# Sliding-window attention in batches of two query blocks with a lag of one batch, inside a decoder trunk

### What does this kernel compute?

```python
def swa_sink_mixer(x, k2, v2, w_q, b_q, sinks, w_out, b_out):
    q = (x @ w_q + b_q).reshape(Bsz, nb, BLK, KVH_B, GRP_B, DH_B)
    s = jnp.einsum('bnqkgd,bnpkd->bnkgqp', q, k2).astype(jnp.float32) * (DH_B ** -0.5)
    i = jnp.arange(BLK)[:, None]
    j = jnp.arange(2 * BLK)[None, :]
    rel = i + BLK - j
    band = (rel >= 0) & (rel < WINDOW)
    valid = band[None] & ((jnp.arange(nb) > 0)[:, None, None] | (j >= BLK)[None])
    s = jnp.where(valid[None, :, None, None], s, -jnp.inf)
    sk = sinks.astype(jnp.float32).reshape(KVH_B, GRP_B)[None, None, :, :, None, None]
    mx = jnp.maximum(jnp.max(s, axis=-1, keepdims=True), sk)
    p = jnp.exp(s - mx)
    p = p / (jnp.sum(p, axis=-1, keepdims=True) + jnp.exp(sk - mx))
    o = jnp.einsum('bnkgqp,bnpkd->bnqkgd', p.astype(v2.dtype), v2)
    return o.reshape(Bsz, S, NH_B * DH_B) @ w_out + b_out
```

### What was edited?

Two neighbouring query blocks of a pair form a batch (32 batches instead of 64 steps), and every operation of the softmax takes the four (head, block) tiles of a batch at once, but for the exponentials, of which there are four of 129 columns. In batch r TensorE issues the scores of r, the transposes of r-1, some steps of the query projection (now half a row block's columns at a time, three products each, spread over 29 batches), and the values of r-1. VectorE does the masks of r-1, then merge, maximum and, behind the exponentials, the scaling of r. ScalarE does the copy, the output copy of r-2 and the exponentials of r. Scores alternate between two pairs of PSUM banks, transposes take one bank and the outputs one. The exponentials are written in place over the merged scores; the masked probabilities of the block before move into a slot of the weight ring, so that the ring's order for the last query units changes and one weight form for the layer behind is loaded after the last values. `keep_le` is the mask of the merge; `stream_hi` and `stream_lo` prepare the first item behind the attention.

```diff
@@ -141,7 +145,7 @@
             base, turn = base + RING * turn, 0
         self.base, self.turn = base, turn
         self.n = base + RING * turn
-        self.slot = (base + 5) % RING
+        self.slot = QUERY_SLOT[base - FIRST_QUERY] if base >= FIRST_QUERY else (base + 5) % RING
         self.raw = base % RAW
         self.in_loop = not isinstance(turn, int)
...
@@ -165,7 +169,21 @@
     ATT_SCALE = float(DH_B) ** -0.5
     PAIRS = NH_B // 2
     HEAD_ROWS = 2 * NH_A - 1
-    STEPS = PAIRS * TT
+    BATCHES = PAIRS * TT // 2
+    OF_PAIR = TT // 2
+    QUERY_STEPS = [(u, half, k) for u in range(1, PAIRS) for half in range(2) for k in range(KT)]
+    def query_done(r):
+        return QUERY_AHEAD + (len(QUERY_STEPS) - QUERY_AHEAD) * min(r + 1, BATCHES - 3) // (BATCHES - 3)
+    def query_steps(r):
+        return QUERY_STEPS[0 if r < 0 else query_done(r - 1):query_done(r)]
+    for u in range(1, PAIRS):
+        for half in range(2):
+            assert query_done(OF_PAIR * u - 2 + 2 * half) >= QUERY_STEPS.index((u, half, KT - 1)) + 1
     U_GATES = 0
...
@@ -421,10 +440,10 @@
         kTb = at("kT_b", [P, S], o_T)
         vb = at("v_b", [P, TT, P], o_T + TILE)
-        PTc = at("probsT_cur", [P, 2, 2, P], o_T + 2 * TILE)
-        PTp = at("probsT_prev", [P, 2, 2, P], o_T + 2 * TILE + 2048)
-        Sm = at("S_merged", [P, 2, 2, P + 1], o_T + 3 * TILE)
-        Pr = at("probs", [P, 2, 2, P + 1], o_T + 3 * TILE + 2080)
+        PTc = at("probsT_cur", [P, 2, 4, P], o_T + 2 * TILE)
+        PTp = at("probsT_prev", [P, 2, 4, P], o_ring + 3 * TILE)
+        Sm = at("S_merged", [P, 2, 4, P + 1], o_T + 3 * TILE)
+        assert o_T + 3 * TILE + 2 * 4 * (P + 1) * 4 <= o_C
         vT = at("vT_b", [P, S], o_R + 7 * TILE)
         key_raw = at("key_w_raw", [P, 1024], o_T + TILE)
         key_hi = at("key_w_hi", [P, 1024], o_T + 3 * TILE, F32R)
...
@@ -910,10 +929,14 @@
                 load_stream(runs[1][i])
             sp.wait_ge(lo_ready, UNITS)
             sp.wait_ge(*x_free[1])
+            over_probs = (run_rows[1][0], NQ - 1)
             for q in range(NQ):
                 for r in run_rows[1][0:2]:
-                    load_form(sp, r, q)
+                    if (r, q) != over_probs:
+                        load_form(sp, r, q)
             store_oT(6)
+            sp.wait_ge(oT_ready, BATCHES)
+            load_form(sp, *over_probs)
             store_oT(7)
             run(1)
             sp.wait_ge(out_stored, 16 * TT)
...
@@ -1192,7 +1215,9 @@
                     return
                 act.wait_ge(unit_gained, u.n + 1)
-                if u.in_loop or u.n >= RING:
+                if u.base > U_Q + LEAD:
+                    act.wait_ge(unit_begun, u.n - RING + 3)
+                elif u.in_loop or u.n >= RING:
                     act.wait_ge(unit_begun, u.n - RING + 2)
                 act.activation(unit_hi(u), unit_raw(u), ACT.Copy).then_inc(hi_ready, 1)
...
@@ -1542,52 +1567,55 @@
                 write_hi(Unit(U_KV + j))
             uses.stage(BANK_012)
             uses.stage(BANK_45)
-            def query_out(u, b0, K, k):
-                for half in range(2):
-                    act.wait_ge(bank_full[b0 + half], K[b0 + half] + k + 1)
-                    if half == 0 and u == PAIRS - 1:
-                        act.wait_ge(bout_added, TT)
-                    act.activation(yT[:, u, half * 512:(half + 1) * 512], ps[:, b0 + half, :], ACT.Identity,
-                                   bias=bq[:, 1, u:u + 1], scale=ATT_SCALE).then_inc(bank_free[b0 + half], 1)
+            def query_half(u, half, b, full):
+                act.wait_ge(bank_full[b], full)
+                if u == PAIRS - 1 and half == 0:
+                    act.wait_ge(bout_added, TT)
+                act.activation(yT[:, u, half * 512:(half + 1) * 512], ps[:, b, :], ACT.Identity,
+                               bias=bq[:, 1, u:u + 1], scale=ATT_SCALE).then_inc(bank_free[b], 1)
             write_hi(Unit(U_Q) + LEAD)
-            write_hi(Unit(U_Q + 1) + LEAD)
             act.wait_ge(bq_scaled, 1)
-            query_out(0, 6, uses.stage(BANK_67), 0)
+            K = uses.stage(BANK_67)
+            for half in range(2):
+                query_half(0, half, 6 + half, K[6 + half] + 1)
             uses.stage(BANK_45)
             Kq = uses.stage({0: PAIRS - 1, 1: PAIRS - 1})
-            for s in range(STEPS + 4):
-                u, n = divmod(s, TT)
-                if 0 <= s - (STEPS - 5) < NQ:
-                    stream_hi(runs[1][0], s - (STEPS - 5))
-                if s < STEPS:
-                    if n == 0 and 0 < u < PAIRS - 1:
-                        write_hi(Unit(U_Q + u + 1) + LEAD)
-                    if n == TT - 1 and u + 1 < PAIRS:
-                        query_out(u + 1, 0, Kq, u)
-                    if s >= 2:
-                        act.wait_ge(probs_ready, s - 1)
-                    if n < 2:
-                        act.activation(Sm[:, s % 2, :, P], sink[:, u::PAIRS], ACT.Copy).then_inc(sink_set, 1)
-                    if n > 0:
-                        act.wait_ge(scores_ready, s + 1)
-                        act.activation(Sm[:, s % 2, :, 0:P], ps[:, 2:4, 0:P], ACT.Copy).then_inc(prev_copied, 1)
-                e = s - 1
-                if 0 <= e < STEPS:
-                    act.wait_ge(negmax_ready, e + 1)
-                    if e >= 2:
-                        act.wait_ge(probsT_ready, e - 1)
-                    for a in range(2):
-                        m = act.activation(Pr[:, e % 2, a], Sm[:, e % 2, a], ACT.Exp, bias=st[:, e % 4, 0, a:a + 1],
-                                           accum_out=st[:, e % 4, 1, a:a + 1])
-                    m.then_inc(probs_ready, 1)
-                e = s - 4
-                if 0 <= e < STEPS:
+            for r in range(BATCHES + 2):
+                u, m = divmod(r, OF_PAIR)
+                if r < BATCHES:
+                    if r >= 2:
+                        act.wait_ge(probsT_ready, r - 1)
+                    act.activation(Sm[:, r % 2, :, P].rearrange("p (a i) -> p a i", a=2),
+                                   sink[:, u::PAIRS].unsqueeze(2).to_broadcast([P, 2, 2]), ACT.Copy).then_inc(sink_set, 1)
+                    act.wait_ge(scores_ready, r + 1)
+                    s0 = 2 + 2 * (r % 2)
+                    first = int(m == 0)
+                    act.activation(Sm[:, r % 2, first::1 + first, 0:P],
+                                   ps[:, s0:s0 + 2, :].rearrange("p a (i c) -> p (a i) c", i=2)[:, first::1 + first, 0:P],
+                                   ACT.Copy).then_inc(prev_copied, 1)
+                    if m == 0 and 0 < u < PAIRS - LEAD:
+                        write_hi(Unit(U_Q + u) + LEAD)
+                    for v, half, k in query_steps(r - 1) if r else ():
+                        if k == KT - 1:
+                            query_half(v, half, half, Kq[half] + v)
+                e = r - 2
+                if 0 <= e < BATCHES:
                     act.wait_ge(oT_ready, e + 1)
-                    act.activation(yT[:, e // TT, (e % TT) * P:(e % TT + 1) * P], ps[:, 6 + e % 2, 0:P], ACT.Copy
-                                   ).then_inc(oT_copied, 1)
+                    ue, me = divmod(e, OF_PAIR)
+                    act.activation(yT[:, ue, 2 * me * P:2 * (me + 1) * P], ps[:, 7, 0:2 * P],
+                                   ACT.Copy).then_inc(oT_copied, 1)
+                if r < BATCHES:
+                    act.wait_ge(negmax_ready, r + 1)
+                    for j in range(4):
+                        act_j = act.activation(Sm[:, r % 2, j], Sm[:, r % 2, j], ACT.Exp, bias=st[:, r % 4, 0, j:j + 1],
+                                               accum_out=st[:, r % 4, 1, j:j + 1])
+                    act_j.then_inc(probs_ready, 1)
+                for q in range(NQ):
+                    if r == BATCHES - 2 + q // 2:
+                        stream_hi(runs[1][0], q)
             run(1)
...
@@ -2053,49 +2081,51 @@
                 dve.wait_ge(bank_full[4 + j], K[4 + j] + 1)
                 dve.tensor_copy(vb[:, 4 * j:4 * j + 4, :], ps[:, 4 + j, :].rearrange("p (c n) -> p c n", c=4)
                                 ).then_inc(bank_free[4 + j], 1)
-                write_lo(Unit(U_Q + j) + LEAD)
+                if j == 0:
+                    write_lo(Unit(U_Q) + LEAD)
             uses.stage({0: PAIRS - 1, 1: PAIRS - 1})
-            le = keep_le[:].bitcast(U32).unsqueeze(1).to_broadcast([P, 2, P])
-            cur = keepT_cur[:].unsqueeze(1).to_broadcast([P, 2, P])
-            prv = keepT_prev[:].unsqueeze(1).to_broadcast([P, 2, P])
-            for s in range(STEPS + 3):
-                u, n = divmod(s, TT)
-                if s in (STEPS - 3, STEPS, STEPS + 2):
-                    stream_lo(runs[1][0], {STEPS - 3: 0, STEPS: 3, STEPS + 2: 6}[s])
-                if s < STEPS:
-                    if n == 0 and 0 < u < PAIRS - 1:
-                        write_lo(Unit(U_Q + u + 1) + LEAD)
-                    if n == 0:
```

(171 more changed lines are left out.)

### What did one profiled run look like?

How to read it: one execution, slowest core, us unless ns; L and a number is a source line. 1 busy time by engine, 2 the same in 40 slices (tenths; PEclk the granted TensorE clock), 3 DMA queues, 4 the chain that set the end, 5 groups by cost and what they waited for, 6 DMA issues and landing times.

```text
span 2072.7 us, 29248 instructions
## 1 busy us (share of the span) xinstructions
PE 2019.2 (97%) x9992; PEld 1660.2 (80%) x9992; DVE 1349.9 (65%) x1929; ACT 925.3 (45%) x1951; POOL 1211.6 (58%) x1058
## 2 busy tenths in 40 slices
PE   7899999999999999999999999899999999999998
PEld 6788989878888888888878666588788888888886
DVE  7654652668777777464665677768776676645567
ACT  6444343365545545432344444536545444432233
POOL 5532520664888988565664111264888797756565
PEclk9999999999999999999999999999999999999999
DMA  5655545843777787795844000564567667688673
GB/s 154 194 189 181 184 156 203 304 133 122 254 234 258 238 255 244 252 393 169 269 136 85 28 22 22 203 213 122 176 231 251 226 229 249 213 306 313 203 257 139
DMA packets 295431, 415.03 MB, mean 200 GB/s; under 512 B 40040, under 2 KB 218232, under 8 KB 295296
## 3 DMA queue, kind: packets, MB, share of 16 engines
q1 hardware_dynamic: 260752, 307.87, 45.3%
q10 hardware_dynamic: 33120, 100.68, 13.5%
q0 software_dynamic: 1424, 4.77, 0.8%
HBM read 259.09 MB, written 154.17 MB: 199 GB/s over the span
## 4 chain that ended last, share of the span: by engine, by line
PE 86%; DVE 7%; ACT 3%; issue 2%; DMA 1%; POOL 0%; SPq 0%; ACTq 0%; DVEq 0%; POOLq 0%
PE ps L2216 21%; PE ps L2218 21%; PE ps L2217 21%; PE ps L2119 8%; PE ps L2121 4%; PE ps L2480 1%; PE ps L2339 1%; PE ps L2340 1%; PE ps L2336 1%; PE ps L2271 1%; PE ps L2509 1%; DVE mats L1652 1%; PE ps L2499 1%; DVE forms L1750 1%; PE ps L2385 1%
## 5 line engine op out<-in xcount | busy, mean ns | idle before, releaser
L2216 PE MATMUL ps<-forms,mats 128*128 128x512 f32 x2016 | 789.6, 392 | 5.5 <-ACT part L1302 2.3
L2218 PE MATMUL ps<-forms,mats 128*128 128x512 f32 x2016 | 785.9, 390 | 0.0
L2217 PE MATMUL ps<-forms,mats 128*128 128x512 f32 x2016 | 785.8, 390 | 0.0
L1007 POOL TENSOR_TENSOR mats<-sum_a,mats 128x256 fp32r<-128x256 f32 (+2 forms) x384 | 405.6, 1061 | 365.4 <-ACT mats L1241 364.4
L2216 PEld LDWEIGHTS ps<-forms,mats 128*128 128x128 f32 x2016 | 379.4, 188 | 90.8 <-issue 10.2
L2218 PEld LDWEIGHTS ps<-forms,mats 128*128 128x128 f32 x2016 | 379.3, 188 | 79.2
L2217 PEld LDWEIGHTS ps<-forms,mats 128*128 128x128 f32 x2016 | 379.5, 188 | 77.6
L1675 DVE TENSOR_TENSOR X<-ps,X 128x512 f32<-128x512 f32 x390 | 268.4, 690 | 218.4 <-PE ps L2218 216.1
L1241 ACT ACTIVATE mats<-sum_a 128x256 fp32r<-128x256 f32 (+2 forms) x392 | 201.6, 516 | 324.0 <-PE ps L2218 306.7
L1652 DVE TENSOR_TENSOR mats<-stream_raw,mats 128x256 fp32r<-128x256 f32 (+2 forms) x302 | 277.1, 919 | 18.7 <-ACT mats L1241 18.0
L1241 ACT ACTIVATE mats<-stream_raw 128x256 fp32r<-128x256 f32 (+2 forms) x302 | 156.6, 519 | 249.6 <-PE ps L2218 246.1
(11 more groups left out here) (230 smaller groups left out, 2696.2 us busy)
## 6 DMA issues: line engine op xcount, KB each, us to landing
forms<-scratch_forms ACTq DMA_DIRECT2D x182, 512.0 KB, 5.4
scratch_forms<-prep_forms SPq DMA_DIRECT2D x161, 512.0 KB, 3.5
stream_raw<-in_w_gate_up_dram SPq DMA_DIRECT2D x88, 512.0 KB, 5.4
scratch_forms<-head_forms SPq DMA_DIRECT2D x49, 512.0 KB, 2.6
scratch_hidden<-hidden SPq DMA_DIRECT2D x84, 256.0 KB, 5.5
prep_raw<-in_w_down_dram SPq DMA_DIRECT2D x38, 512.0 KB, 5.7
stream_raw<-scratch_hidden SPq DMA_DIRECT2D x32, 512.0 KB, 4.6
forms<-scratch_forms SPq DMA_DIRECT2D x28, 512.0 KB, 8.1
```

What stands on the lines that cost most here:

```text
L1007: pool.tensor_tensor(blocks(m[:, q, 1, :], it.width), stream_source(it, q), blocks(m[:, q, 0, :].bitcast(F32), it.width), ALU.subtract).th ...
L2216: mm(dst, ah, bh, start=OPENS[q] and k == 0, stop=False, skip_group_check=True)
L2217: mm(dst, ah, bl, start=False, stop=False, skip_group_check=True)
L2218: m = mm(dst, al, bh, start=False, stop=k == w - 1, skip_group_check=True)
```

### How long did it take before?

| | before |
|---|---|
| median of 3 runs | 2073.29 us (2072.57 to 2074.59) |
| span of the profiled execution | 2072.7 us |
| TensorE matmul busy | 2019.2 us (97%) |
| VectorE busy | 1349.9 us (65%) |
| ScalarE busy | 925.3 us (45%) |
| GpSimd busy | 1211.6 us (58%) |
| chain that ended last: TensorE, VectorE, ScalarE | 86%, 7%, 3% |
| granted TensorE clock, 1147 to 1160 us, 1160 to 1312 us, 1312 to 1340 us | 0.87, 1.00, 0.88 |

### What was expected?

A loop of dependent work through the engines was to bound attention: fill 5.9, 31 turns 187.6, blankings 2.1, end 3.6, together 199.2 us against 191.25; with 2 us for the clock about +10 us: 2083 us, range 2074 to 2091.

### Faster or slower?

Slower: a run takes 1.0% more time than it did.

With the change the kernel takes 2094.79 us (median of 4 runs, 2091.32 to 2096.36) against 2073.79 us before (median of 4): a ratio of 1.0102, 95% interval 1.0087 to 1.0116. It is 21.0 us slower.

What follows compares the result with a forecast made beforehand.

Steps and rivals of the forecast that it cites:

- A loop of dependent work sets the pace of the new order: Attention: transposes, masks, merge, maximum, exponentials, reciprocal, scaling were to take 6.05 us a turn, against TensorE's about 5.7 us.
- No operation beyond the loop's own would lengthen it: Attention: the 6.05 us turn summed TensorE, VectorE and ScalarE operations and about 0.15 us of semaphores, nothing for GpSimd.
- 31 equal turns: Attention after a first fill of 5.9 us: 31 turns of 6.05 us were to make 187.6 us.
- seven blankings: At a pair's start in the attention, on the loop: 2.1 us in all.
- the allowance for the clock: Near the attention's end TensorE idles more, so its clock may fall: 2 us more.
- TensorE's own work for a batch is 5.7 us: Attention batches with projection: about 5.7 us of TensorE work each; half of that in the last three batches.
- The forecast's case for a faster kernel: Loop turns under 5.6 us, TensorE stays the bound at 5.7 us a batch: attention about 186, kernel 2068 us; chance 0.08.
- The last batches show the loop in full, and the clock falls near the end: Last three batches: TensorE's work halves, all the loop's length shows; more idling may lower the clock, 2 us more.
- From the last transposes to the first product behind the attention: End of the attention: last masks, values and copy were to take 3.6 us.

### Why was the prediction right in its direction and too small?

The forecast was a slowdown of 10 us to 2083 us, at most 2091; measured are 21 us, 2094.79. The main cause is the one that it named, a loop of dependent work of 6.05 us for each batch; what it missed is that GpSimd's additions of the output bias hold up an operation on that loop, some 9 us. Its parts:

- *A loop of dependent work sets the pace of the new order.* Right, and the main cause of the slowdown. In the changed kernel the transposes of one batch lead through VectorE's masks of it, merge and maximum of the next batch, four exponentials, reciprocal and scaling to the next transposes: 6.05 us in the trace, forecast 6.05, while TensorE waits 0.75 to 1.25 us in an undisturbed turn of mid attention. With VectorE's masks alone put behind merge and maximum, the kernel took 2071.83 us, 23 us less, on the same batches, some 14 of them by the shorter loop and some 9 because the scalings then met no addition of GpSimd; with the scores issued one batch earlier besides, 2049.97 us, and TensorE was busy for 130.00 of 130 us.
- *No operation beyond the loop's own would lengthen it.* This is the step that failed. The sum held 31 equal turns and seven blankings and nothing for GpSimd, whose eight additions of the output bias start when a batch's scores are ready, one for every third batch. Four of them were running when VectorE's scaling was issued, which then took 2.30 to 2.77 us instead of 0.69: 7.1 us, all of it on the loop, and 1.7 us more in the turns behind two of them, where TensorE's granted clock was 0.82 and 0.78. With the additions started behind the scalings the attention took 200.60 us instead of 209.55, and the kernel 2088.03 us. The forecast had 201.2 us for the attention, the allowance for the clock included. The kernel before has one such meeting of full length, a scaling of 2.58 us against a median of 0.43 in its 64 steps; two more scalings come near an addition's end and take 0.57 and 0.56 us. That sign was passed over:

```profile
1151.70 2.37 POOL L1175 TENSOR_TENSOR X<-X,b_out_row 128x1024 f32<-128x1024 f32 x1 [5.25 <-PE ps L2480]
```

```profile
1151.77 2.58 DVE L2097 TENSOR_TENSOR probs<-probs,softmax_cols 128x256 f32<-128x256 f32 x1
```

- The Trainium skill says this beforehand ("SBUF — State Buffer", the section "SBUF: two separate sides"): a VectorE operation with two SBUF inputs and a GpSimd operation that reads SBUF exclude each other, and whichever starts first holds the port for its whole length. The traces agree in both orders: a scaling issued behind an addition's start ended 0.54 to 0.55 us after the addition did, four times, and an addition issued 0.09 us behind a scaling took 2.85 us, not 2.34.
- *TensorE's own work for a batch is 5.7 us.* Too large: with no wait left it is 5.42 us with four projection half steps (twelve products), and the turns average 5.05 us (31 in 156.54 us, from the first scaling to the last). Two steps of the kernel before took 6.06 us for as many products. The forecast's case for a faster kernel, in which TensorE stays the bound, gave 2068 us; with both orders changed the kernel took 2050. The batch as such is a gain, the order of the work around it the loss.
- *The last batches show the loop in full, and the clock falls near the end.* Right: the turns behind the last projection are 6.03 to 6.05 us long, TensorE waits 1.97, 0.37 and 2.21 us in them ahead of the transposes, and its granted clock from 1334 to 1358 us is 0.75. From the last transposes to the first product behind the attention it took 5.03 us and not 3.6; how much of this is the clock was not taken apart. The blankings cost 0.4 us each and not 0.3.
- About 3 us of the measured difference lie ahead of the attention. Its start scatters from 1144.0 to 1148.3 us over the profiles of the changed kernel and its variants, whose code is the same up to there; no forecast could hold it. With the 8.4 us by which the attention itself was longer than forecast (209.55 against 201.2 us) it makes nearly the whole error of 11.8 us. Of the 8.4 us, 7.1 are the four long scalings.

### What carries over to other kernels?

Before operations are merged to save hand-overs, write down the loop that goes through all engines once, from an operation to the same operation of the next turn, in each engine's program order, and compare its length with the busiest engine's work for a turn; fewer stages in flight may cost more than the hand-overs give. Where the loop is longer, look first for work in it that merely stands ahead in an in-order engine: here moving two masks by two places was worth 23 us, of which some 9 came from scalings that no longer met GpSimd's additions, and moving the scores by one 22 more. And once a loop sets the pace, an engine that can hold up an operation on it is on the path too, however rarely it works: here eight additions cost 9 us.

### What did the runs show of the hardware?

- A stall of the same length did not always lower TensorE's clock. In the changed kernel TensorE was idle four times for 3.04 or 3.05 us ahead of transposes, at 1173.60, 1231.27, 1269.72 and 1290.61 us. Behind the first two the products kept 0.23 us from start to start, at a granted clock of 1.00; behind the other two they soon went to 0.43 us, the lower of the clock's two levels, and back within the batch. The granted clock of stretches with or behind the last three, in the column behind POOL's:

```profile
1228.00:1240.00 12.00, 8.21 (x55) 5.95 (x51) 8.41 (x12) 4.35 (x17) 2.34 (x1) 1.00 0.15 44
1272.00:1278.00 6.00, 6.00 (x41) 4.50 (x40) 2.71 (x6) 2.41 (x11) 0.00 (x0) 0.82 0.00 0
1292.00:1298.00 6.00, 6.00 (x39) 4.46 (x38) 2.79 (x5) 2.02 (x10) 0.00 (x0) 0.78 0.00 0
```

- VectorE's 512-wide masks, with one source in PSUM, took 0.68 to 0.69 us throughout, beside GpSimd's additions too (those at 1192.83 and 1193.44 us ran within the addition from 1191.67 to 1194.34); of the loop's 512-wide operations only the scaling, which has two SBUF sources, was held up.
